# Second buffers and one more step in cross-attention, row sums and two VectorE passes in the out-projection, a last stage without GpSimd

## The edit

Cross-attention gets two buffers each for `P`, `Pn` and `pT` (the second ones in `UN`), so waits on them look two items back. The loops run 19 steps: transposes and the grouped matmul are of item i-2, PV of item i-3. The grouped matmul stands directly behind the scores, the copies `yp` and `yx` ahead of `ub` on ScalarE, and the pooling adds on VectorE are of item i-1, ahead of the reciprocal, with the `pT` copy last. The four projections of 16 tokens go ahead of the loop (`pe_uh`, `act_uh`).

In the out-projection the residual pass writes row sums, and mean, squares around it (ScalarE) and root take the place of `bn_stats` and `bn_aggr`; `x1Tlo` is copied by VectorE, and the pass with `lnb` goes from GpSimd to VectorE. `nmr` becomes a `tensor_scalar`. In the last stage ScalarE keeps square and root only; VectorE does (x - mean) * `lnw` and then times reciprocal plus `lnb` for the tile before, and GpSimd does nothing.

```diff
-        P = h4(acc_f32(XA0, 1024))
-        Pn = acc_bf16(XA0 + 4096, 1024)
+        P = [h4(acc_f32(XA0, 1024)), h4(UN[:, 0:1024])]
+        Pn = [acc_bf16(XA0 + 4096, 1024), UN[:, 2048:2560].bitcast(BF16)]
...
         def pe_grp(e, i):
             e.wait_ge(s_ps, i + 1)
             if i > 0:
                 e.wait_ge(s_yp, i)
-            if i % NG == NG - 1 and i < 15:
-                e.wait_ge(s_ub, i + 2)
+            else:
+                e.wait_ge(s_ub, 1)
...
         def act_exp(e, i):
             e.wait_ge(s_mx, i + 1)
-            if i > 0:
-                e.wait_ge(s_pn, i)
+            if i >= 2:
+                e.wait_ge(s_pn, i - 1)
...
         def pool_pn(e, i):
             e.wait_ge(s_rs, i + 1)
-            if i > 0:
-                e.wait_ge(s_pt, i)
+            if i >= 2:
+                e.wait_ge(s_pt, i - 1)
...
         def act_out(e):
...
                     e.copy(out=x1T, in_=tph).then_inc(s_x1T, 1)
-                    e.wait_ge(s_tpl, t + 1)
-                    e.copy(out=x1Tlo[:], in_=tpl).then_inc(s_xlo, 1)
+                if s < NT:
+                    sm, nmean, ss, s1, r1, nmr = ln_small(s)
+                    e.wait_ge(s_nmean, s + 1)
+                    e.activation(out=sqo, in_=xo[s % 4], func=AF.Square, bias=nmean, accum_out=ss).then_inc(s_sq, 1)
+                    e.wait_ge(s_sq, s + 1)
+                    e.activation(out=s1, in_=ss, func=AF.Sqrt, scale=1.0 / D, bias=epsT[:, 0:1]).then_inc(s_s1, 1)
+                    e.wait_ge(s_nmr, s + 1)
+                    e.activation(out=xo[s % 4], in_=xo[s % 4], func=AF.Identity, scale=r1, bias=nmr).then_inc(s_nrm, 1)
...
         def dve_out(e):
...
+                    e.tensor_copy(out=x1Tlo[:], in_=tpl).then_inc(s_xlo, 1)
+                if s < NT:
...
+                    e.scalar_tensor_tensor(out=xo[s % 4], in0=xo[s % 4], scalar=ALPHA, in1=PB[s % 2][:], op0=ALU.mult, op1=ALU.add,
+                                           accum_out=sm).then_inc(s_res, 1)
+                    e.wait_ge(s_res, s + 1)
+                    e.tensor_scalar(out=nmean, in0=sm, scalar1=-1.0 / D, scalar2=None, op0=ALU.mult).then_inc(s_nmean, 1)
...
-                    e.scalar_tensor_tensor(out=nmr, in0=mv1[:, 0:1], scalar=-1.0, in1=r1, op0=ALU.mult, op1=ALU.mult).then_inc(s_nmr, 1)
...
+                    e.tensor_scalar(out=nmr, in0=nmean, scalar1=r1, scalar2=None, op0=ALU.mult).then_inc(s_nmr, 1)
                 if 0 <= t < NT:
                     e.wait_ge(s_lw, t + 1)
                     e.tensor_tensor(out=ACC[:, t, :], in0=xo[t % 4], in1=lnb[:], op=ALU.add).then_inc(s_x1, 1)
...
         def dve_final(e):
...
-                if i > 1:
-                    t = i - 2
+                if i > 0:
+                    t = i - 1
                     o = ob[t % 4]
-                    e.wait_ge(s_fact, 3 * t + 3)
-                    e.tensor_tensor(out=o, in0=o, in1=lnw[:], op=ALU.mult).then_inc(s_fw, 1)
-                if i < NT:
-                    e.wait_ge(s_fact, 3 * i + 2)
-                    e.reciprocal(out=r_, in_=sd).then_inc(s_fd, 1)
-                    e.wait_ge(s_fd, 3 * i + 2)
-                    e.tensor_tensor(out=nm_, in0=nmean, in1=r_, op=ALU.mult).then_inc(s_fd, 1)
-
-        def pool_final(e):
-            for t in range(NT):
-                e.wait_ge(s_fw, t + 1)
-                e.tensor_tensor(out=ob[t % 4], in0=ob[t % 4], in1=lnb[:], op=ALU.add).then_inc(s_fb, 1)
+                    sm, nmean, ss, sd, r_ = f_sm(t)
+                    e.wait_ge(s_fd, t + 1)
+                    if t >= 4:
+                        e.wait_ge(s_st[t % 4], 64 + 16 * (t // 4))
+                    e.scalar_tensor_tensor(out=o, in0=ACC[:, t, :], scalar=nmean, in1=lnw[:], op0=ALU.add, op1=ALU.mult).then_inc(s_fw, 1)
+                    e.wait_ge(s_fact, 2 * t + 2)
+                    e.reciprocal(out=r_, in_=sd).then_inc(s_fw, 1)
+                    e.wait_ge(s_fw, 2 * t + 2)
+                    e.scalar_tensor_tensor(out=o, in0=o, scalar=r_, in1=lnb[:], op0=ALU.mult, op1=ALU.add).then_inc(s_fb, 1)
```

More of the change, by code:

```diff
@@ L900, in act_pool @@
             if g == 0:
-                if i > 0:
-                    e.wait_ge(s_ub, i)
-                e.copy(out=ub[0][:, 0:16], in_=bank(7)[:, 0:16])
-            elif i > 0:
-                e.wait_ge(s_tail, (i - 1) // NG * 3 + (i - 1) % NG + 1)
+                e.copy(out=ub[0][:, 0:16], in_=uh[:, gi * 16:gi * 16 + 16])
+            else:
+                e.wait_ge(s_tail, i - gi + 1)
             e.copy(out=ub[0][:, 16:UW], in_=bank(6)).then_inc(s_ub, 1)
@@ L927, in act_xa @@
                 act_xq(e, n)
-            for i in range(18):
+            act_uh(e)
+            for i in range(19):
                 if i < 16:
@@ L1087, in ln_small @@
             o = 80 + t % 2 * 20
-            return (small[:, o:o + 12].rearrange("p (c s) -> p c s", c=2), small[:, o + 12:o + 14], small[:, o + 14:o + 15],
-                    small[:, o + 15:o + 16], small[:, o + 16:o + 17])
+            return [small[:, o + i:o + i + 1] for i in range(6)]
         def sp_xo(e, t):
@@ L1203, in dve_out @@
                     e.wait_ge(s_r1, s + 1)
-                    e.scalar_tensor_tensor(out=nmr, in0=mv1[:, 0:1], scalar=-1.0, in1=r1, op0=ALU.mult, op1=ALU.mult).then_inc(s_nmr, 1)
-        def pool_out(e):
-            for s in range(NT + 2):
-                t = s - 2
-                if t >= 0:
-                    e.wait_ge(s_hib, t + 1)
-                    if t >= 2:
-                        e.wait_ge(s_tpl, t - 1)
-                    e.tensor_tensor(out=lob[t % 2], in0=ACC[:, t, :], in1=hib[t % 4], op=ALU.subtract).then_inc(s_lob, 1)
-                t = s - 1
+                    e.tensor_scalar(out=nmr, in0=nmean, scalar1=r1, scalar2=None, op0=ALU.mult).then_inc(s_nmr, 1)
                 if 0 <= t < NT:
@@ L1217, in pool_out @@
                     e.tensor_tensor(out=ACC[:, t, :], in0=xo[t % 4], in1=lnb[:], op=ALU.add).then_inc(s_x1, 1)
+        def pool_out(e):
+            for t in range(NT):
+                e.wait_ge(s_hib, t + 1)
+                if t >= 2:
+                    e.wait_ge(s_tpl, t - 1)
+                e.tensor_tensor(out=lob[t % 2], in0=ACC[:, t, :], in1=hib[t % 4], op=ALU.subtract).then_inc(s_lob, 1)
         un = lambda o, n: UN[:, o:o + n]
@@ L1543, in build_program @@
         ob = [m_f32(8192 + i * 4096, 1024) for i in range(4)]
+        sqf = m_f32(24576, 1024)
         def f_sm(t):
             o = (t % 4) * 20
-            return [small[:, o + i:o + i + 1] for i in range(7)]
+            return [small[:, o + i:o + i + 1] for i in range(5)]
         def sp_final_load(e, t):
```

137 lines of the change are left out of this document (64 added, 73 removed).

## The computation

```python
proj = x @ w_in[l]
u_pool, r_q, r_k, r_v, r_g, xa_q, gate_logits = jnp.split(proj, split_points, axis=-1)
y_pool = multiscale_pool(u_pool, ...)      # trailing mean over 2, 4, 8, 16 tokens minus the token, 128x128 map per group, scale
y_ret = ...                                # retention, 4 heads, group norm, swish gate
y_xa = memory_cross_attention(xa_q, mem, w_mem_kv[l])   # 4 heads of 128, 256 memory tokens
g = jax.nn.sigmoid(gate_logits)            # three branches of 1024 channels
merged = g[0] * (y_pool @ w_br_pool) + g[1] * (y_ret @ w_br_ret) + g[2] * (y_xa @ w_br_xa)
x = layer_norm(ALPHA * x + merged @ w_out, ln1_w, ln1_b)
moe = hierarchical_moe(x, ...)             # top-1 group of 4, top-2 of its 8 SwiGLU experts
x = layer_norm(ALPHA * x + moe, ln2_w, ln2_b)

def memory_cross_attention(q, mem, w_mem_kv):
    s = jnp.einsum('bshd,bmhd->bhsm', qh, kh) * XA_HEAD_DIM ** -0.5
    p = jax.nn.softmax(s, axis=-1)
    return jnp.einsum('bhsm,bmhd->bshd', p, vh)

def layer_norm(x, w, b):
    xc = x - mean(x);  return xc * rsqrt(mean(xc * xc) + LN_EPS) * w + b
```

## The kernel as it stood

| | |
|---|---|
| median of 3 runs | 1498.97 us (1495.77 to 1509.78) |
| profiled execution | 1500.48 us; span of its slowest core (core 2) 1498.9 us |
| spans of the 8 cores | 1477.1 to 1498.9 us |
| busy over the span | PE 1011.1 us (67%), DVE 690.7 (46%), ACT 481.9 (32%), POOL 488.0 (33%) |
| chain that ended last | PE 35%, DMA 20%, DVE 15%, ACT 9%, issue 9%, POOL 9% |

### Its profile

The page is one execution under the profiler, slowest core; times in us unless marked ns, Lnnn a source line. Parts: engine busy times, 40 slices in busy tenths (PEclk is TensorE's granted clock), DMA queues, the critical chain, the costliest instruction groups (busy, mean ns, idle before and its releaser), DMA issues.

```text
span 1498.9 us, 19389 instructions; the slowest of 8 cores (1477.1 to 1498.9 us)
## 1 busy us (share of the span) xinstructions
PE 1011.1 (67%) x5880; PEld 515.7 (34%) x5990; DVE 690.7 (46%) x1262; ACT 481.9 (32%) x922; POOL 488.0 (33%) x469
## 2 busy tenths in 40 slices
PE   4889999989997765999976662354554566675000
PEld 2444555544443332444433342222222233332000
DVE  4636777741214554444446665621221222323786
ACT  3624544541125443222224542021111122222442
POOL 1025666650002321110025451232333334442233
PEclk9999999999999976999998885587887888888555
DMA  9793699999999533899994212399999988995663
GB/s 142 124 139 53 99 116 112 110 112 142 142 121 131 90 63 75 115 111 112 118 212 149 85 57 85 82 277 261 273 280 264 285 234 227 235 257 186 237 244 120
DMA packets 62405, 235.12 MB, mean 157 GB/s; under 512 B 14880, under 2 KB 19616, under 8 KB 53216
## 3 DMA queue, kind: packets, MB, share of 16 engines
q0 software_dynamic: 42448, 142.48, 57.3%
q1 hardware_dynamic: 19856, 91.38, 19.1%
HBM read 308.89 MB, written 95.94 MB: 270 GB/s over the span
## 4 chain that ended last, share of the span: by engine, by line
PE 35%; DMA 20%; DVE 15%; ACT 9%; issue 9%; POOL 9%; DVEq 1%; another core or an unknown queue 0%; POOLq 0%; ACTq 0%; SPq 0%
DMA A<-x1d,ixt 18%; PE pb L1034 7%; PE pb L499 6%; PE pb L1461 4%; PE pb L1039 4%; PE pb L726 3%; PE pb L731 3%; POOL ACC L1217 2%; POOL M L701 2%; POOL ACC L965 2%; DVE ACC L982 2%; DVE small L1204 2%; ACT ACC L892 1%; DVE ACC L1598 1%; DVE ACC L1596 1%
## 5 line engine op out<-in xcount | busy, mean ns | idle before, releaser
L499 PE MATMUL pb<-RING,A 128*128 128x512 bf16 x744 | 169.0, 379 | 5.4 <-ACT lnw L427 1.7
L1451 PE MATMUL pb<-identb,A 128*128 128x128 bf16 x504 | 45.8, 244 | 150.9 <-DMA A<-x1d,ixt 150.8
L1641 POOL DMA_DIRECT2D wb<-w_exp x96 | 51.7, 540 | 239.8 <-DVE M L1070 143.4
L1521 DVE COPY A<-pb 128x1024 bf16<-128x1024 bf16 x63 | 43.2, 685 | 146.3 <-PE pb L1451 141.6
L499 PEld LDWEIGHTS pb<-RING,A 128*128 128x128 bf16 x768 | 73.6, 98 | 90.2 <-issue 9.4
L1531 DVE TENSOR_TENSOR A<-pb,A 128x256 bf16<-128x256 f32 x63 | 26.7, 425 | 156.9 <-ACT A L1502 151.1
L1451 PEld LDWEIGHTS pb<-identb,A 128*128 128x128 bf16 x504 | 37.1, 109 | 172.6 <-issue 165.5
L1461 PE MATMUL pb<-RING,A 128*128 128x512 bf16 x319 | 92.6, 436 | 5.4 <-issue 3.6
L1064 DVE TENSOR_TENSOR ACC<-pb,ACC 128x512 bf16<-128x512 f32 x64 | 44.3, 692 | 100.5 <-PE pb L1039 88.8
L1413 POOL DMA_INDIRECT A<-x1d,ixt x63 | 64.3, 1021 | 65.1 <-issue 64.2
L1050 ACT ACTIVATE ACC<-pb 128x512 f32<-128x512 f32 x64 | 38.2, 597 | 124.3 <-PE pb L1034 124.3
(11 more groups left out here) (267 smaller groups left out, 2242.1 us busy)
## 6 DMA issues: line engine op xcount, KB each, us to landing
wb<-w_exp POOLq DMA_DIRECT2D x96, 512.0 KB, 17.2
RING<-wb SPq DMA_DIRECT2D x32, 1536.0 KB, 20.8
A<-yd SPq DMA_DIRECT2D x32, 512.0 KB, 4.4
RING<-w_early POOLq DMA_DIRECT2D x15, 1024.0 KB, 36.8
A<-x_own SPq DMA_DIRECT2D x16, 512.0 KB, 3.8
y_out<-M SPq DMA_DIRECT2D x16, 512.0 KB, 2.7
ACC<-w_early POOLq DMA_DIRECT2D x6, 1024.0 KB, 27.3
A<-x_ownT POOLq DMA_DIRECT2D x4, 1024.0 KB, 26.7
```

Source lines behind the costliest of these rows:

```text
L499: ins = e.matmul(PB[pr][:, hf * 512:(hf + 1) * 512], lhsT=xT[:, k, t * 128:(t + 1) * 128], rhs=wv[:, k, :], start=(k == 0), stop=(k == 7))
L1451: ins = e.transpose(out=tp6[:, k, :], in_=XG[u % NXG][:, k * 128:(k + 1) * 128], identity=identb[:])
L1641: e.dma_start(out=wb[rows, cols], in_=w_exp[rows, cols]).then_inc(s_wc[ei // 8], 16)
```

## Expected

The prediction saw three 16-step loops bound by chains of waits, no engine full. Savings of 50 (attention), 41 (out-projection) and 21 (last stage), 112 together, took 1500.5 us to 1388, stated as 1389, range 1370 to 1420.

## Measured

Faster: a run takes 6.7% less time than it did.

The changed kernel takes 0.9326 of the time of before, 95% interval [0.9242, 0.9411]: 1400.93 and 1402.10 us, where before took 1502.7 (median of four executions in the same rounds, 1495.77 to 1509.78). Two more executions of the changed kernel, 1451.62 and 1491.11, had one die at a lower clock; such executions and dies are left out of every comparison, row and stretch here (which leaves cores 0 to 3 of e12). The forecast was 1389, with a range of 1370 to 1420.

What follows compares the result with a forecast made beforehand.

Steps and rivals of the forecast that it cites:

- its own spread: Whole run: the main forecast without the rivals, 1374 to 1403 us, given a chance of 0.60.
- the reserve that made 94: Attention: step terms summed to 92 us, taken as 94 because the clock had been 0.92 and 0.64 in stretches.
- (c): Attention rival: TensorE's clock falls, say to 0.7, its step is 7.1 us, 24 us more, 1413; chance 0.10.
- (d): Attention rival: one new buffer doesn't free its loop, half the gain, 25 us less, 1414; chance 0.05.
- (e): Merge rival: denser TensorE work lowers the clock there, run slower, 1555 at clock 0.5; chance 0.01.
- I cost that at nothing: Attention: GpSimd's weight and cast issues come closer together; DMA share was 0.66 and 0.34, so 0 us.
- the cover: Attention: the time over which weight and cast issues were spread; if gone, the merge would wait for its weights.
- N + 1.9: Out-projection: N is tile s's nmr step; the x1Tlo copy ends 1.9 us later, when TensorE was to start.
- it just fits: Out-projection: TensorE's 4.9 us of work and hops fit its 6.15 us, down to a clock of about 0.85.
- (a): Out-projection rival: GpSimd's pass holds the mean too, period 6.95 us, 10 us more, 1400; chance 0.12.
- (b): Last-stage rival: it becomes DMA-bound at 228 GB/s, its 21 us are not won, 1410; chance 0.08.
- The 166 and 418 us: Merge (166 us) and mixture-of-experts stretch (418 us), both forecast to keep their times.

Runs made afterwards that it cites:

- e12: Changed kernel with late logits, both affine passes before VectorE's copy, ScalarE's cast before normalisation, expert loads at tiles 7, 10, 13: 0.9296 of before.
- e3: Changed kernel with cross-attention and pooling put back as before: 1455.17 and 1460.74 us against 1511 of before.
- e2: Changed kernel with 12 expert-weight casts moved from attention to the first 12 tiles of the out-projection: 0.9424 of before.
- e6: Changed kernel with 12 expert-weight casts moved from attention into retention tiles 0 to 3: 0.9360 of before.
- e7: Changed kernel with late logits, both affine passes before VectorE's copy in the out-projection, and the casts moved as in e6: 0.9369 of before.
- e10: Changed kernel with the three expert-weight loads issued at tiles 7, 10 and 13 of the out-projection: 0.9379 of before.
- e8: Kernel e1 with GpSimd making each lob twice per tile: 0.9499 of before.
- e1: Changed kernel with TensorE's out-projection step reordered to projection, logits of tile s-4, then transposes of tile s-3: 0.9345 of before.
- e11: Changed kernel with the last stage put back as before: one run, 1441.79 us.

## Afterwards

### Why the prediction was right and where it was wrong

**In attention and the last stage the mechanism held; in the out-projection one step of it failed, and one cost was put at nothing.** The time, 1401, lay 12 us above the forecast and inside its own spread of 1374 to 1403. The misses are 2.8 in attention, 5.3 behind the merge and 10.2 in the out-projection, less 5.9 won where nothing or less was forecast. Of these 5.9, 4.9 (the start, and the sort and the experts) have no reason that a run shows: that the time stayed so near is partly luck.

**Attention, 47.2 for 50.** TensorE-bound steps were 5.00 (5.1 forecast), VectorE-bound ones 5.94 (5.9). The terms add up to 92, and 96.6 were measured; 2 of the missing 4.6 us stood in the reserve that made 94. Against its own terms, the first thirteen steps took 66.0 for 64, with one of 6.0 where group 2 begins; the four steps with four adds, 24.8 for 24.4; and the end, 5.1 for 3, with TensorE's small matmuls at a lower clock (the last rows of attention above). The hold of the adds by GpSimd's `Pn` pass, which the prediction priced in the out-projection only, is 0.33 a step there. Rivals (c), (d) and (e) fell: the clock went up, 0.84 to 0.94, no buffer failed to free its loop, and the merge kept its 0.99.

**"I cost that at nothing" was wrong by 5.3 us** (3.6 as the median of the cores). The casts that had 144 us now have 97, at a DMA share of 1.00 there and 1.01 in the merge. The prediction did name the cover and said that the merge would wait for its weights if it went; it was not the merge that waited (166.1 us, full) but the first residual pass behind it, for its tile, 10.1 us for 4.8. e3 shows the cost (5.5 to 6 on one chip), e2, e6 and e7 that it is the casts', and e10 that it is not the expert loads'.

**Out-projection, 30.8 for 41.** The `lnw` pass is held as forecast, to 1.08 after the end of GpSimd's. But it shows 1.49 and 1.86 in turn where 2.4 was forecast, as VectorE's round starts later for the wait described next; that the hold can be on the path is shown by e8, in e1's order. The step that failed is that TensorE has from N + 1.9 to the next residual pass, 6.15 us for 4.9 of work, so that "it just fits". It counted from the copy `x1Tlo` on VectorE and passed over `x1T`, which stands on ScalarE behind the normalisation and the cast: 1.24 + 1.04 + 1.00 and hops, so that TensorE starts at 818.01, which is N + 3.9 (`nmr` at 814.09) and not N + 1.9. From there logits, transposes and projection take until the residual pass at 823.55, 5.5 us. That pass is two tiles on from the one at 810.51, so the loop is 13.04 us for two steps. It costs 6.53 instead of 6.3 a step late (1.4 us in six steps), and 6.86 early, where the clock was 0.82 (7.1 in nine, against a sum that also took 2 off for the first three). e1, which opens this loop, has 6.34, near the 6.3 of the forecast with the hold. Another 2.5 us are the tail, 9.9 for 7.4: the last `lnb` pass is held for 1.93. These are 11.0 us over the forecast's own 99.9; its saving, 141.7 - 99.9, was 41.8 and not 41.

**Rival (a) fell.** The mean took 0.154 in each of 16 tiles, also wholly beside a GpSimd pass (811.84 inside 810.23 to 812.36). The Trainium skill, "SBUF — State Buffer", section "Who interferes with whom", says that `tensor_scalar` can enter a mode that takes both ports, when its operands meet conditions; the prediction read this as "would be held". For this operation of one element per partition the trace shows no hold, and the measurement decides.

**Last stage, 22.0 for 21.** 5.50 a tile for 5.6, no operation of one element over 0.16. Rival (b) fell: the share rose to 0.79 at 256 GB/s, more than the 228 at which it would have stopped, and VectorE was busy 83.1 of 90 us and set the pace. e11 shows the saving by itself.

**The 166 and 418 us** between stayed, and 3.4 us (2.4 as the median of the cores) came back in the stretch of the sort and the experts, for which no run has a reason.

### What to carry to other kernels

When a loop is shortened by one engine's order, follow each buffer that the next engine waits for to its own last writer, and count what stands ahead of that writer in its queue: two copies of a pair can lie on two engines, and the later one sets the time. Work that was spread over a slow stage is traffic that a faster stage has to take in less time; find who issues it, and which small load stands behind it. The hold of a VectorE pass behind a GpSimd pass moves with the order of the instructions, and pays off only if the next wait (here for a small load behind three large ones) is taken away with it.
